# Two more seven-product pairs per gate-up stage, a shared start of four down tiles, and one low part moved to VectorE

## What was changed

Pairs 20 and 21 become seven-product pairs. The first four tiles of the down stage are made together, so that each activation tile serves four weight blocks before the next is needed, in banks 4 to 7; its weights are laid out in that order. GpSimd's work for a unit of a seven-product pair is the four sums alone; the low part of the third plain pair of blocks (A22) moves into VectorE's instruction, which now covers six blocks. High parts of activations 0 to 3 go into a slot of the weight sums, and are made in the last pair, with their low parts after the last pair's scaling; the rest of both follow the last pair.

```diff
--- before.py
+++ after.py
@@ -39,7 +39,7 @@
 TURNED = 7
 LEADS = 4
 OUT1_LEADS = 2
-RINGS = {"down": (6, 7, 0, 1, 2, 3, 6, 7), "out2": (0, 1, 2, 3, 0, 1, 6, 7), "gate": (0, 1, 2, 3, 6, 7, 0, 1),
+RINGS = {"down": (4, 5, 6, 7, 0, 1, 6, 7), "out2": (0, 1, 2, 3, 0, 1, 6, 7), "gate": (0, 1, 2, 3, 6, 7, 0, 1),
          "proj": (2, 3, 6, 7, 0, 1, 6, 7)}
 UNIT = 8
 
@@ -54,10 +54,11 @@
 LB_FLOOR = 1e-30
 PLE_T = PLE // P
 
-SUM_PAIRS = tuple(range(4, 20))
+SUM_PAIRS = tuple(range(4, 22))
 A11, A12, A22, A21 = (slice(n, n + 2) for n in (0, 2, 4, 6))
 S1, S2, S3, S4 = (slice(n, n + 2) for n in (0, 2, 4, 6))
 ACT_OVER_SUMS = 16
+ACT_OVER_WEIGHTS = 4
 
 D_FOUR = 512
 D_SSD = 1536
@@ -441,8 +442,12 @@
                 yield begin, n, uniform(begin)
                 begin = n
 
-        def hi_of(k):
-
+        def hi_of(gu, k):
+
+            if k < ACT_OVER_WEIGHTS:
+                slot = (first_block[gu] // UNIT + 2 * FT - SLOTS) % SLOTS
+                over = (w_sums_hi, w_sums_lo)[k // 2][:, slot]
+                return over.rearrange("p (k a) f -> p k (a f)", k=2)[:, k % 2]
             return act_hi[0][:, k] if k < ACT_OVER_SUMS else act_hi[1][:, k - ACT_OVER_SUMS]
 
         def units_at(stage, m):
@@ -514,9 +519,7 @@
                 pool.wait_ge(*after("w_added", (u, 1)))
                 pool.tensor_tensor(s[:, S2], s[:, S1], w[:, A11], ALU.subtract).then_inc(*done("w_added", (u, 2)))
                 pool.wait_ge(*after("w_added", (u, 2)))
-                pool.tensor_tensor(s[:, S4], w[:, A12], s[:, S2], ALU.subtract).then_inc(*done("w_added", (u, 4)))
-                pool.wait_ge(unit_high, u + 1 - WHOLE_UNITS)
-                return pool.tensor_tensor(wlo[:, i, A22], w[:, A22], whi[:, i, A22].bitcast(F32), ALU.subtract)
+                return pool.tensor_tensor(s[:, S4], w[:, A12], s[:, S2], ALU.subtract)
 
             def own_terms(g):
 
@@ -617,13 +620,13 @@
 
                 for u in range(summed[0], upto):
                     if u in sum_units:
-                        act.wait_ge(*after("w_added", (u, 4)))
+                        act.wait_ge(unit_split, u + 1 - WHOLE_UNITS)
                         act.activation(w_sums_hi[:, u % SLOTS], w_sums[:, u % SLOTS], ACT.Copy).then_inc(*done("sum_high", u))
                 summed[0] = max(summed[0], upto)
 
             def tile_ready(stage, m, k):
 
-                used = (first_block[stage] + (m + 1) * k) // UNIT
+                used = (first_block[stage] + (max(m + 1, LEADS) if stage[0] == "down" else m + 1) * k) // UNIT
                 high_parts(used + SLOTS - 1)
                 act.wait_ge(*after("product", (stage, m)))
 
@@ -1148,7 +1151,7 @@
 
                             for k in ks:
                                 act.wait_ge(*after("act_formed", (q, k)))
-                                act.activation(hi_of(k), act_raw[:, k], ACT.Copy).then_inc(*done("act_high", (q, k)))
+                                act.activation(hi_of(gu, k), act_raw[:, k], ACT.Copy).then_inc(*done("act_high", (q, k)))
 
                         for j in range(FT):
                             own = units_to(q) + 2 * j
@@ -1161,21 +1164,20 @@
                                 act.activation(merged[:, 0], bank[acc_of[first_tile[gu] + 2 * j]][:, 0:HALF], ACT.Copy)\
                                     .then_inc(*done("first_copied", (q, j)))
                             if j == FT - 1:
-                                act_highs(range(12, 16))
+                                act.wait_ge(*after("product", ("unit", own + 2 - SLOTS)))
+                                act_highs(range(ACT_OVER_WEIGHTS))
                             tile_ready(gu, 2 * j + 1, KT)
                             high_parts(own + SLOTS + 2)
                             sum_highs(own + SLOTS + 1)
                             act.wait_ge(*after("gate_scaled", (q, j)))
                             act.activation(bank[acc_of[first_tile[gu] + 2 * j] + 2 * (j in SUM_PAIRS)], tmp[0][:], ACT.Silu)\
                                 .then_inc(*done("silu", (q, j)))
-                            if j == FT - 3:
-                                act_highs(range(4))
-                            elif j == FT - 2:
-                                act_highs(range(4, 12))
-                            elif j < 2:
+                            if j < 2:
                                 x_sum_highs((2 * j, 2 * j + 1))
                         high_parts(units_to(q) + 2 * FT + SLOTS)
-                        act_highs(range(16, FT))
+                        for n in range(3):
+                            act_highs(range(4 + 6 * n, 10 + 6 * n))
+                            high_parts(units_to(q) + 2 * FT + SLOTS + n + 1)
                         y_out(("down", layer, s // 2), q, FT, y_over_x)
                     elif s == 1:
 
@@ -1983,7 +1985,7 @@
                             if u in sum_units:
                                 i = u % SLOTS
                                 v.wait_ge(*after("unit_high", ("unit", u)))
-                                v.tensor_tensor(wlo[:, i, 0:4], raw[:, i, 0:4], whi[:, i, 0:4].bitcast(F32), ALU.subtract)\
+                                v.tensor_tensor(wlo[:, i, 0:6], raw[:, i, 0:6], whi[:, i, 0:6].bitcast(F32), ALU.subtract)\
                                     .then_inc(*done("whole_low", u))
 
                         def sum_low(u):
@@ -2004,7 +2006,7 @@
 
                             for k in ks:
                                 v.wait_ge(*after("act_high", (q, k)))
-                                v.tensor_tensor(act_lo[:, k], act_raw[:, k], hi_of(k).bitcast(F32), ALU.subtract)\
+                                v.tensor_tensor(act_lo[:, k], act_raw[:, k], hi_of(gu, k).bitcast(F32), ALU.subtract)\
                                     .then_inc(*done("act_low", (q, k)))
 
                         for j in range(FT):
@@ -2052,16 +2054,14 @@
                             elif j == 1:
                                 x_sum(2)
                                 x_sum(3)
-                            elif j == FT - 2:
-                                act_lows(range(8))
                             elif j == FT - 1:
-                                act_lows(range(8, 16))
+                                act_lows(range(ACT_OVER_WEIGHTS))
                             v.wait_ge(*after("up_scaled", (q, j)))
                             v.wait_ge(*after("silu", (q, j)))
                             v.tensor_tensor(act_raw[:, j], bank[b + 2 * (j in SUM_PAIRS)], tmp[2][:], ALU.mult)\
                                 .then_inc(*done("act_formed", (q, j), bank_of=t))
                             whole_low(own + 2 * j + 4)
-                        act_lows(range(16, FT))
+                        act_lows(range(ACT_OVER_WEIGHTS, FT))
                         for m in range(KT):
                             sq_add("y_sq", q, m)
                         last_copy(("down", layer, s // 2), q, y_over_x)
@@ -2138,7 +2138,7 @@
             def product(stage, tiles, k_tiles, hi, lo, source, key, after_first=None, leading=False, after_tile=None):
 
 
-                leads = LEADS if leading else 1
+                leads = LEADS if leading or stage[0] == "down" else 1
                 order = [([*range(leads)], k) for k in range(k_tiles)]
                 order += [([m], k) for m in range(leads, tiles) for k in range(k_tiles)]
                 for ms, k in order:
@@ -2146,7 +2146,7 @@
                         if k == 0 and ms[0] % 2 == 0:
                             sum_pair(stage, ms[0] // 2)
                         continue
-                    x_h, x_l = (hi_of(k) if stage[0] == "down" else hi[:, k]), lo[:, k]
+                    x_h, x_l = (hi_of(("gu", *stage[1:]), k) if stage[0] == "down" else hi[:, k]), lo[:, k]
                     if leading and k == 0 and ms[0] == 0:
                         for e in range(2):
                             s = slice(e * HALF, e * HALF + HALF)
@@ -2177,7 +2177,7 @@
                         if m == 0:
 
                             pe.wait_ge(*after(source + "_high", key(k)))
-                        split = leading and m < leads
+                        split = 1 < leads and m < leads
                         pe.matmul(acc[acc_of[t]][:], whi[:, u % SLOTS, i], x_h, start=(k == 0), stop=False, skip_group_check=split)
                         pe.matmul(acc[acc_of[t]][:], wlo[:, u % SLOTS, i], x_h, start=False, stop=False, skip_group_check=split)
                     if leading and m < leads and k == k_tiles - 1:
@@ -2189,7 +2189,7 @@
 
                             pe.wait_ge(*after(source + "_low", key(k)))
                         mm = pe.matmul(acc[acc_of[t]][:], whi[:, u % SLOTS, i], x_l, start=False, stop=(k == k_tiles - 1),
-                                       skip_group_check=leading and m < leads)
+                                       skip_group_check=1 < leads and m < leads)
                         keys = [("unit", u)] if i == UNIT - 1 else []
```

(2 more changed lines are left out.)

## What the kernel has to compute

```python
D_MODEL, SEQ, DEPTH_2, D_FF = 1024, 512, 2, 2816

def swiglu(x, w_gu, w_down):
    gate, up = jnp.split(x @ w_gu, 2, axis=-1)
    return (jax.nn.silu(gate) * up) @ w_down

def hybrid_layer(h, ...):
    h = h + 0.5 * rmsnorm_2(swiglu(rmsnorm_2(h, norm_g[0]), ffn1_gu, ffn1_down), norm_g[1])
    ...
    h = h + 0.5 * rmsnorm_2(swiglu(rmsnorm_2(h, norm_g[4]), ffn2_gu, ffn2_down), norm_g[5])
```

## Where the time went without the edit

| | |
|---|---|
| time, median of 3 runs | 2588.76 us (2586.07 to 2589.52) |
| profiled execution | 2587.75 us, span 2585.9 us |
| TensorE (PE) matmul busy | 2530.0 us, 98% |
| VectorE (DVE) busy | 1624.6 us, 63% |
| ScalarE (ACT) busy | 1129.6 us, 44% |
| GpSimd (POOL) busy | 1547.3 us, 60% |
| chain that ended last | PE 90%, DVE 5% |
| VectorE low part of four plain blocks (line 1986) | 128 of mean 1,049 ns, idle before them 4.1 us |
| VectorE low part of weight sums (line 1994) | 128 of mean 1,555 ns, idle before them 65.2 us (ScalarE) |
| GpSimd between 738.99 and 778.96 us (pairs of seven products) | busy 39.32 of 39.97 us |
| VectorE there | busy 36.92 of 39.97 us |

### Its profile

How to read it: one execution, slowest core, us unless ns; L and a number is a source line. 1 busy time by engine, 2 the same in 40 slices (tenths; PEclk the granted TensorE clock), 3 DMA queues, 4 the chain that set the end, 5 groups by cost and what they waited for, 6 DMA issues and landing times.

```text
span 2585.9 us, 38831 instructions
## 1 busy us (share of the span) xinstructions
PE 2530.0 (98%) x14668; PEld 2142.4 (83%) x14668; DVE 1624.6 (63%) x2277; ACT 1129.6 (44%) x1710; POOL 1547.3 (60%) x1760
## 2 busy tenths in 40 slices
PE   7999999999999999999999999999999999999997
PEld 3888777678998877778998877999887777999886
DVE  7888667537995058738995047898128656897125
ACT  6323323536444244446444246445234466445234
POOL 1334377557996544237996545998544315998543
PEclk9999999999999999999999999999999999999999
DMA  7212111222323222112323222333222102333222
GB/s 302 71 58 98 52 45 42 82 98 82 112 102 106 90 96 69 39 66 83 110 102 106 90 102 78 107 107 106 98 90 80 66 28 80 107 108 105 98 98 74
DMA packets 63850, 234.68 MB, mean 91 GB/s; under 512 B 7360, under 2 KB 8000, under 8 KB 63168
## 3 DMA queue, kind: packets, MB, share of 16 engines
q1 hardware_dynamic: 61616, 223.06, 25.1%
q10 hardware_dynamic: 2064, 9.26, 1.0%
HBM read 230.00 MB, written 2.10 MB: 90 GB/s over the span
## 4 chain that ended last, share of the span: by engine, by line
PE 90%; DVE 5%; issue 1%; ACT 1%; POOL 1%; DMA 0%; ACTq 0%; SPq 0%; DVEq 0%; POOLq 0%
PE banks L2191 15%; PE banks L2181 14%; PE banks L2182 14%; PE banks L2212 8%; PE banks L2210 8%; PE banks L2211 8%; PE banks L2613 2%; PE banks L2619 2%; PE banks L2614 2%; PE banks L2309 1%; POOL wlo L495 1%; PE banks L2399 1%; DVE banks L1272 1%; PE banks L2733 1%; PE banks L2682 1%
## 5 line engine op out<-in xcount | busy, mean ns | idle before, releaser
L495 POOL TENSOR_TENSOR wlo<-raw,whi 128x256 fp32r<-128x256 f32 x1072 | 843.8, 820 | 958.8 <-ACT whi L610 958.3
L610 ACT ACTIVATE whi<-raw 128x1024 fp32r<-128x1024 f32 (+1 forms) x396 | 388.7, 984 | 340.4 <-PE banks L2191 187.4
L2181 PE MATMUL banks<-xhi,whi 128*128 128x512 f32 x896 | 354.4, 395 | 2.6 <-DVE z L2072 2.6
L2182 PE MATMUL banks<-xhi,wlo 128*128 128x512 f32 x896 | 349.1, 390 | 0.0
L2191 PE MATMUL banks<-xlo,whi 128*128 128x512 f32 x928 | 335.2, 395 | 2.2 <-DVE xlo L1280 2.2
L1244 DVE TENSOR_TENSOR sq_sum<-sq_sum,tmp 128x512 f32<-128x512 f32 x52 | 37.4, 719 | 428.4 <-ACT tmp L642 428.4
L2191 PE MATMUL banks<-act_lo,whi 128*128 128x512 f32 x704 | 273.9, 389 | 0.0
L1994 DVE TENSOR_TENSOR w_sums_lo<-w_sums,w_sums_hi 128x1024 fp32r<-128x1024 f32 x128 | 199.1, 1555 | 65.2 <-ACT w_sums_hi L621 65.2
L2210 PE MATMUL banks<-x_sums_hi,w_sums_hi 128*128 128x256 f32 x768 | 217.4, 283 | 0.0
L2212 PE MATMUL banks<-x_sums_lo,w_sums_hi 128*128 128x256 f32 x768 | 217.3, 283 | 0.0
L2211 PE MATMUL banks<-x_sums_hi,w_sums_lo 128*128 128x256 f32 x768 | 217.3, 283 | 0.0
(11 more groups left out here) (498 smaller groups left out, 6393.3 us busy)
## 6 DMA issues: line engine op xcount, KB each, us to landing
raw<-in_stream SPq DMA_DIRECT2D x396, 512.0 KB, 3.2
ada_raw<-in_stream SPq DMA_DIRECT2D x24, 512.0 KB, 7.1
h<-in_x ACTq DMA_DIRECT2D x2, 2048.0 KB, 9.1
out<-h SPq DMA_DIRECT2D x4, 512.0 KB, 2.6
ctx_raw<-in_ctx ACTq DMA_DIRECT2D x1, 1024.0 KB, 13.3
dft_t<-in_dft_t ACTq DMA_DIRECT2D x1, 1024.0 KB, 4.8
ple_raw<-in_ple ACTq DMA_DIRECT2D x2, 512.0 KB, 3.2
mixpar<-in_mixpar ACTq DMA_DIRECT2D x2, 384.0 KB, 3.4
```

Source lines behind the costliest of these rows:

```text
L495: piece = pool.tensor_tensor(wlo[:, i, s], raw[:, i, s], whi[:, i, s].bitcast(F32), ALU.subtract)
L610: act.activation(whi[:, u % SLOTS, used], raw[:, u % SLOTS, used], ACT.Copy)\
L2181: pe.matmul(acc[acc_of[t]][:], whi[:, u % SLOTS, i], x_h, start=(k == 0), stop=False, skip_group_check=split)
L2182: pe.matmul(acc[acc_of[t]][:], wlo[:, u % SLOTS, i], x_h, start=False, stop=False, skip_group_check=split)
```

## Measured

New time over old: 1.0041, so close to no change.

The changed kernel takes 2599.4 us (median of 6 runs, 2596.09 to 2600.31) against 2588.51 us for the kernel before in the same comparison: a ratio of 1.0041, with a 95% interval of 1.0029 to 1.0052, so 10.9 us slower.

The account below looks back on a forecast made before the run. The prediction took TensorE to bound the kernel where the change acts. From 2588.8 us, 6.4 saved by pairs and 11.4 added by waits gave 2593.8, with a little for VectorE 2594.0 us; range 2588.0 to 2600.0.

Parts of the forecast that it names:

- Saving of the pairs: Gate-up stages: two more seven-product pairs in each of four stages, 0.80 us shorter each, give 6.4 us back.
- Wait at the seam: Start of each down stage: TensorE waits 2.7 to 3 us for the first low part, about 11.4 us in all.
- the sum: Whole kernel: 2588.8 - 6.4 + 11.4 = 2593.8 us, with a little for VectorE 2594.0 us.
- VectorE and GpSimd in the pairs: Seven-product pairs: third low part leaves GpSimd, freeing no matmul; VectorE takes it at 0.3 to 0.5 us and should hold.
- The way to the other side: Start of each down stage: low part ready before TensorE asks, no wait, 2582.4 us; chance of faster 0.13.

## Review

### Why the forecast direction was right and the middle of it too low

**The main cause.** The change put seven-product pairs right in front of the down stage. VectorE works through its list in order, and the first low part of the activations stands there behind the last pair's four merges and two scalings. TensorE waited for it 2.96 us at each of four seams (where a gate-up stage ends and its down stage begins), 11.8 us in all, and then ran at half the clock behind such waits, for another 5.7 us by an experiment that filled them. Eight pairs, each 0.80 us shorter, saved 6.4 us. The sum, +11.1 us, is close to the measured +10.9 us (2599.4 against 2588.51 us). With those low parts moved ahead of the merges, and nothing else altered, the kernel took 2580.35 us: both losses vanish.

**Saving of the pairs: right.** The prediction took 10.08 us for a seven-product pair and 10.88 us for a plain one, 6.4 us for eight. After the change the pairs still end 10.08 us apart; the changed kernel with pairs 20 and 21 plain again took 2587.36 us, 7.0 us more than the 2580.35 us of the kernel that has the eight pairs and whose low parts come ahead of the merges, so that the pairs are worth about what was foreseen once nothing waits.

**Wait at the seam: right.** It foresaw the first low part some 4.5 us after the last pair ends, 2.7 to 3 us late, 11.4 us over four stages. The trace has 4.81 us and 2.96 us late, 11.8 us. The order of a list decided it, and not how busy an engine was: VectorE was idle for 3.12 us before the last pair ended. The Trainium skill says in PSUM — Partial Sum Buffer (Engine vs sequencer instructions) that VectorE's queue is strict FIFO; the trace agrees, the low part starts at 810.76 us, 3.6 us after the first merge, although its inputs had been there since 806.6.

**What failed: the sum went from the wait to the time in full, with no term for what an idle TensorE costs afterwards.** The prediction added 0.2 us, and gave it to VectorE, where 5.7 us were due, and came out at 2594.0 instead of 2599.4. Twelve more matmuls in front of each down stage, which kept TensorE busy through the wait and made nothing come earlier, took the kernel to 2593.68 us with a granted clock of 1.00 at every seam. So 5.7 us between the medians (5.1 us with each kernel against its own runs of before) were matmuls at 1.2 GHz in place of 2.4. In the one profiled execution of the changed kernel two of the four seams show the lower clock, with about 1.4 us lost in each; with the waits filled, the stretches behind these two were 1.39 and 1.42 us shorter, and the one behind a seam at full clock 0.03 us. That the longer runs met the lower clock at all four is inferred from their mean clock of 0.993 to 0.995 and from the sum, and no trace of such a run is there. The measured time stayed 0.6 us inside the stated range of 2588.0 to 2600.0 us; that was luck, as no term for the clock had gone into the range. The Trainium skill has the mechanism in TensorE: Matmul & The Clock Gate (Part 1, What's actually happening): the clock of TensorE goes by how busy it has lately been, at one of two rates, and what a run meets of it varies. The trace agrees on both points, with 0.50 and 1.00 behind waits of the same 2.8 us.

**VectorE and GpSimd in the pairs: right.** The third low part was expected to cost VectorE 0.3 to 0.5 us a unit and to hold; it cost 0.31 us, and about half of that showed in VectorE's busy time, as its low parts of the weight sums became shorter (from 1,555 to 1,472 ns on average), which is part of the rest. VectorE was busy 38.14 of 39.97 us in four pairs, against 36.92 before, and TensorE did not wait for it once. GpSimd went from 39.32 to 29.82 us in the same stretch, and that bought nothing: with the low parts ahead of the merges, the kernel took 2580.35 us with the block on VectorE and 2580.61 us with it on GpSimd.

**The way to the other side** that the prediction named, a low part that is ready in time, 2582.4 us, is what the kernel with the low parts ahead of the merges does, at 2580.35 us. Of the 2 us between them 0.9 us lies in the runs of before that each is measured from (2588.8 and 2587.89 us). Against its own runs the kernel is 7.5 us faster by the medians, with an interval of 3.9 to 9.6 us, so the forecast saving of 6.4 us lies inside it and the rest cannot be told from noise.

### What to carry to other kernels

When a stage is made shorter or its last step longer, look at what the next stage wants first and where that stands in each engine's list: an operation whose inputs are long there belongs in front of the wait, and not behind it. Price a new wait of TensorE of some microseconds at more than its length: here 2.96 us of idle time cost up to 4.4 us. An engine that is 98% busy, but on which the bottleneck does not wait, needs no relief: taking 9.5 of GpSimd's 39.3 us from it in four pairs saved nothing.

### What the runs showed of the hardware that was not expected

- After the same wait of 2.8 us TensorE's granted clock was 0.50 and 0.52 at two seams and 1.00 at the two others of one execution, and where it fell it was back at 1.00 after 3.15 us of matmuls. The clock also fell in a part that the change does not touch: behind the same wait of 1.44 us, with a few short matmuls ahead of it, it was 0.51 over 3.33 us in the kernel before (from 298.60 us) and 1.00 in the same place of the changed kernel. Whether this makes the spread of run times, 4.2 us in the changed kernel and 3.5 us before, no trace shows.
- One low part of 128x512 on VectorE took 0.68 us where GpSimd was idle and 1.2 us where GpSimd worked on its weight blocks (two in 2.40 us at 805.89 us in the kernel with the low parts ahead of the merges). The early low parts stood in such a stretch, and it did not matter, because TensorE was not waiting. That GpSimd is the cause was not tested by itself.
